# A two-block network on one core: the pooled branch ahead of the gate, a program end in four stores, and a bank given back

## The chip, the cores and the metric

The kernel runs on one core of a Trainium2 chip. The metric is the device time of one execution in microseconds (us); lower is better. The core has a matrix engine (TensorE, PE in the profile; PEld is its weight load), a vector engine (VectorE, DVE), a scalar engine (ScalarE, ACT), GpSimd (POOL) and a queue that issues transfers (SyncE, SP). The chip is trn2.

## The reference

256 tokens of width 1024 pass through two blocks of two layers each, all in fp32. The first block has a layer with a state-space and a gated linear attention mixer, a layer with latent attention, and a SwiGLU network after each. The second block has the layer that is changed here, a convolution layer, and again a SwiGLU network after each; a last RMS norm ends the program. The changed layer (the retention stage) and the end are:

```python
proj = h @ w_in                                  # 1024 -> 5 x 512
q, k, v, g, u = split(proj)                      # four heads of 128; u has four groups of 128
o = retention(rope(q), rope(k), v)               # two chunks of 128 tokens, a state carried over
o = (o - mean(o)) * rsqrt(var(o) + EPS) * ret_norm_g      # per head
ret_out  = silu(g) * o
pool_out = concat(einsum("sc,cd->sd", (moving average of u over 2, 4, 8, 16) - u, pool_w[i])) * pool_scale
h = h + concat([ret_out, pool_out]) @ w_out      # 1024 -> 1024
...
return rms_norm(h, final_norm_g)                 # y = x * rsqrt(mean(x*x) + EPS) * g
```

## The kernel before

All activations stay in SBUF; the weights stream. `weight_plan` cuts them into some 200 chunks of 128 x 2048 fp32 (1 MB), and SP loads them one after another into `raw`, a ring of three. Each fp32 factor of a product is split in two parts that TensorE multiplies at full rate: ACT rounds a chunk into `whi` (`hi(n)`, line 1132), DVE forms the rest in `wlo` (`lo(n)`, line 1629). Both are rings of three. The activations are split in the same way into `ahi` and `alo`, twelve slots of 128 x 256 in the tile `both`. A product is then three matmuls, lines 447 to 449 (`mm3`). `hi(n)` waits for the load and until TensorE is done with chunk n-3; `lo(n)` waits for `hi(n)`; the load of chunk n+3 waits for `lo(n)`; TensorE waits for `lo(n)` before it uses the chunk.

Each engine has its program written out in order. PSUM has eight banks, which TensorE's program claims by name (`claim`): from a ring in turn, or at a given number, and it waits until the bank's last tenant is gone. A bank in `ring.kept` is skipped. In the latent attention stage four banks `mix0` to `mix3` are kept, and only the first three are released; `mix3` is bank 2, so the rings of the later stages skip it.

The retention stage on TensorE (`ret_stage`): five projections i = 0 to 4 (q, k, v, g, u), each of two chunks with 24 matmuls (`moving`, with slots 0 to 3 and 4 to 7 of the activations), with a signal `rpm{i}` at the end; ACT takes each result out of PSUM (`rp{i}.{t}.gone`), g through Silu. Between them lie plain fp32 matmuls: the turns of q and k (line 453), `scores` (lines 933, 940) and, in the middle of the fifth projection, `values` (lines 949, 955). After the fifth projection come the pooled branch (`po`, lines 979 and 981: u times band matrices; ACT copies it out as `yT`; `pw`, line 988: times pool_w; ACT and DVE split it into `phi` and `plo`), two chunks of the output projection that need only the pooled half (`rows_out`, 24 matmuls each), the turn of the normed and gated retention output (`turn_slots(... "roT" ...)`, line 453), which ACT and DVE split into `rhi` and `rlo`, and the last two chunks. DVE forms the retention output meanwhile: out of PSUM and its moments (lines 1645, 1633, 2186, 2190), then, when g is there, the norm and the gate (lines 1639 and 1633, the signals `ro0`, `ro1`).

The program's end: the last chunk gives four sums of 128 x 512 in the order (t, c) = (0,0), (0,1), (1,0), (1,1), where t is the half of the tokens and c that of the columns. DVE adds each to x (`residual`), ACT squares it with a sum, DVE adds the two sums (`sum_squares`), POOL forms the root's inverse `r8.t` (`rstd`: line 2379, then line 2371), and DVE forms x times the inverse times the weights, 128 x 1024 at a time (line 1642), which SP stores (line 426).

Of the kernel before, what the change touches and what calls it, by code (L numbers as in the profile page):

```python
# [40 lines left out]
def weight_plan():  # L41
# [30 lines left out]
    plan += moving("ret_w_in", 0, 2560) + rows("mix_w_out", 4)[2:] + rows("mix_w_out", 4)[:2] + ffn("2")  # L72
# [240 lines left out]
def build(nc, d_x, d_ws, d_cols, d_c0, d_c1, d_c2, d_gkw2, d_poolw, d_rows, d_pos, d_diag, d_out):  # L313
    ctx = ExitStack()
    with ctx:
# [72 lines left out]
        def sp_program(e):  # L388
# [35 lines left out]
            for t in range(2):  # L424
                e.wait_ge(*at(f"end.{t}"))
                e.dma_start(d_out[0, t * P:(t + 1) * P, :], final_x[:, t, :]).then_inc(
                    *sig("sp.out", f"out.{t}", by=16))
            e.wait_ge(*at("out.1"))
# [3 lines left out]
        def pe_program(e):  # L432
# [365 lines left out]
            def mla_stage():  # L798
# [54 lines left out]
                def mix(i):  # L853
# [14 lines left out]
                    if i % 3 == 1 and j:  # L868
                        ring.kept.discard(spots[f"mix{j - 1}"])

# [41 lines left out]
            def ret_stage():  # L912
# [14 lines left out]
                def scores():  # L927
                    for t in range(2):
                        b = claim(f"rs{t}")
# [6 lines left out]
                    b = claim("rst")  # L936
# [7 lines left out]
                def values():  # L944
                    for t in range(2):
                        b = claim(f"bi{t}", keep=True)
# [5 lines left out]
                    b = claim("cross", keep=True)  # L952
# [5 lines left out]

                for i in range(5):
                    bs = [claim(f"rp{i}.{t}", None if i else 2 + t) for t in range(2)]  # L960
# [6 lines left out]
                    moving(key, n + 1, bs, 512, 4, f"rpm{i}", 4 if i == 0 else None)  # L967
# [4 lines left out]
                for name in ("bi0", "bi1", "cross"):  # L972
                    ring.kept.discard(spots[name])
                for i in range(4):
                    b = claim(f"po{i}")
                    if i == 0:
                        e.wait_ge(*at("ru"))
                    bd = T.cst("bands")
                    e.matmul(b[:, 0:256], T.u[:, 0, 128 * i:128 * i + 128], bd[:, 384 * i:384 * i + 256], start=True,
                             stop=False)  # L980
                    e.matmul(b[:, 128:256], T.u[:, 1, 128 * i:128 * i + 128], bd[:, 384 * i + 256:384 * i + 384],
                             start=False, stop=True).then_inc(*sig(key, f"pom{i}"))
                for i in range(4):
                    b = claim(f"pw{i}")
                    e.wait_ge(*at(f"yT{i}"))
                    if i == 0:
                        e.wait_ge(*at("in.pw"))
                    e.matmul(b[:, 0:256], T.pw[:, 128 * i:128 * i + 128], T.yT[:, i, :], start=True,
                             stop=True).then_inc(*sig(key, f"pwm{i}"))
                bs = open_out(4)  # L990
                ring.over = (0, 1, 2, 3)
                for j in range(2):
                    rows_out(key, 4, CHUNK["mix_w_out", j], bs, (4 + 2 * j, 5 + 2 * j),
                             (f"plo{2 * j}", f"plo{2 * j + 1}"), j == 0, False)
                turn_slots(key, "roT", lambda t, j: T.q[:, t, 128 * j:128 * j + 128], 4, "ro1")
                for j in range(2):
                    rows_out(key, 4, CHUNK["mix_w_out", 2 + j], bs, (8 + 2 * j, 9 + 2 * j),
                             (f"rlo{2 * j}", f"rlo{2 * j + 1}"), False, j == 1,
                             (lambda: turn_half("pe.ffn2", 5, 0)) if j else None)
# [124 lines left out]
        def act_program(e):  # L1124
# [348 lines left out]
            def ret_stage():  # L1473
                key, T = "act.ret", ret
                opening(key, 4, "mixer_norm_g", 0, CHUNK["ret_w_in", 1])
                for i, dst in enumerate((T.q, T.k, T.v, T.g, T.u)):
# [11 lines left out]
                    if i:  # L1488
                        hi(n + 3)
                    e.wait_ge(*at(f"rpm{i}"))  # L1490
                    for t in range(2):
                        if i == 0:
                            e.wait_ge(*at(f"r4.{t}"))
                        run(key, f"rp{i}.{t}.gone", dst[:, t, :], bank(f"rp{i}.{t}")[:, :],
                            ACT.Silu if i == 3 else ACT.Copy, scale=st[:, 4 + t:5 + t])
# [12 lines left out]
                for i, name in enumerate(("rq", "rk", "rv", "rg", "ru")):  # L1508
                    tally.value[name] = at(f"rp{i}.1.gone")
                for i in range(4):  # L1510
                    e.wait_ge(*at(f"pom{i}"))
                    run(key, f"yT{i}", T.yT[:, i, :], bank(f"po{i}")[:, 0:256], ACT.Copy)
                    tally.value[f"po{i}.gone"] = at(f"yT{i}")
                for i in range(4):
                    e.wait_ge(*at(f"pwm{i}"))
                    run(key, f"phi{i}", ahi[:, 4 + i, :], bank(f"pw{i}")[:, 0:256], ACT.Copy, scale=col("pool_scale", i))
                for j in range(2):
                    hi(CHUNK["mix_w_out", j] + 2)
                for j in range(2):
                    fill(key, f"roT.{j}", [8 + 2 * j, 9 + 2 * j], [f"rhi{2 * j}", f"rhi{2 * j + 1}"],  # L1520
# [93 lines left out]
            late_squares("act.end", 8)  # L1614

        def dve_program(e):
# [43 lines left out]
            def fill(key, turned, slots, his, los, gains):  # L1662

                for j, slot in enumerate(slots):
# [268 lines left out]
            def ffn_stage(f):  # L1933
# [170 lines left out]
            def ret_stage():  # L2104
# [40 lines left out]

                for i in range(5):
# [33 lines left out]
                ro = T.q  # L2180

# [439 lines left out]
```

## Time and profile before

| what | value |
|---|---|
| median of 3 runs | 1294.75 us (1293.99 to 1295.26) |
| the profiled execution's own time | 1294.03 us |
| its span in the profile | 1292.2 us |
| TensorE (PE) busy | 1277.2 us, 99% |
| VectorE (DVE) busy | 902.9 us, 70% |
| ScalarE (ACT) busy | 703.2 us, 54% |
| GpSimd (POOL) busy | 102.6 us, 8% |
| DMA | 220.44 MB, mean 171 GB/s |
| granted clock of TensorE, mean | 0.998 |

Times in the profile count from the span's start. A row of a timeline gives start, duration, engine, line, operation and operands, and in brackets how long its engine had been idle and what released it. A matmul's duration reaches until its modelled end, so successive matmuls overlap; the distance from start to start is what each adds. A plain fp32 matmul leaves two records.

### The profile page before, as it was taken

Reading aid. Unit: us, or ns where it says so; the run is one execution under the profiler, and the core shown is the slowest. Engines: PE = TensorE matmul, PEld = TensorE weight load, DVE = VectorE, ACT = ScalarE, POOL = GpSimd, SP = SyncE. Lnnn points to the kernel's source line nnn. Section 1 sums busy time; section 2 is a strip of 40 time slices with the busy share of each in tenths; the row PEclk is TensorE's granted clock in tenths of the full one; section 3 lists DMA queues with packets and bytes.
Section 4 is the critical chain, followed back from the end, with each engine's and each line's share of the span. In section 5 each row is a group of like instructions: output and inputs, shape, how many; then the busy total and the mean of one; then the engine's idle time right before and its main releaser. Section 6 shows DMA issues by size and latency. Waiting matters only on the chain.

```text
span 1292.2 us, 17855 instructions
## 1 busy us (share of the span) xinstructions
PE 1277.2 (99%) x7112; PEld 1099.1 (85%) x7112; DVE 902.9 (70%) x1259; ACT 703.2 (54%) x1046; POOL 102.6 (8%) x137
## 2 busy tenths in 40 slices
PE   9999999999999999999999999999999999999997
PEld 8998778888888898888888888888888998888886
DVE  5967565776677675776667856766666997766665
ACT  5865444655555674654545544545446665654553
POOL 1000000000000420000000000000000870000000
PEclk9999999999999999999999999999999999999999
DMA  6543235465564302455545533776554322455551
GB/s 258 187 169 131 101 110 213 141 238 204 211 225 157 131 33 98 159 202 193 185 180 199 214 144 123 268 260 229 194 181 163 131 99 99 163 201 204 196 178 52
DMA packets 31795, 220.44 MB, mean 171 GB/s; under 512 B 3664, under 2 KB 4048, under 8 KB 5984
## 3 DMA queue, kind: packets, MB, share of 16 engines
q1 hardware_dynamic: 31712, 219.29, 47.0%
q8 instruction: 57, 0.93, 0.3%
q14 instruction: 26, 0.21, 0.0%
HBM read 218.23 MB, written 1.05 MB: 170 GB/s over the span
## 4 chain that ended last, share of the span: by engine, by line
PE 97%; DVE 1%; ACT 1%; DMA 1%; issue 0%; POOL 0%; SPq 0%; POOLq 0%; ACTq 0%; DVEq 0%
PE pb L480 24%; PE pb L447 16%; PE pb L449 16%; PE pb L448 16%; PE pb L482 12%; PE pb L453 3%; PE pb L1019 3%; PE pb L547 1%; PE pb L842 1%; PE pb L865 1%; PE pb L549 1%; DMA raw<-d_ws 1%; PE pb L607 1%; PE pb L619 1%; PE pb L1078 0%; PE pb L674 0%
## 5 line engine op out<-in xcount | busy, mean ns | idle before, releaser
L1629 DVE TENSOR_TENSOR wlo<-raw,whi 128x2048 fp32r<-128x2048 f32 (+1 forms) x200 | 444.0, 2220 | 201.2 <-ACT whi L1132 200.8
L480 PE MATMUL pb<-both,whi 128*128 128x512 f32 x1344 | 476.0, 398 | 0.0
L1132 ACT ACTIVATE whi<-raw 128x2048 fp32r<-128x2048 f32 (+1 forms) x196 | 372.1, 1901 | 77.0 <-PE pb L449 69.9
L482 PE MATMUL pb<-both,wlo 128*128 128x256 f32 x1344 | 377.2, 281 | 0.0
L480 PEld LDWEIGHTS pb<-both,whi 128*128 128x128 f32 x1344 | 252.4, 188 | 61.5
L447 PE MATMUL pb<-whi,both 128*128 128x512 f32 (+1 forms) x728 | 286.8, 394 | 1.9 <-DVE both L1642 1.1
L449 PE MATMUL pb<-whi,both 128*128 128x512 f32 (+1 forms) x728 | 282.6, 388 | 0.0
L448 PE MATMUL pb<-wlo,both 128*128 128x512 f32 (+1 forms) x728 | 281.9, 387 | 0.0
L482 PEld LDWEIGHTS pb<-both,wlo 128*128 128x128 f32 x1344 | 253.8, 189 | 1.5
L1135 ACT ACTIVATE arena<-pb 128x256 f32<-128x256 f32 (+1 forms) x236 | 95.4, 416 | 245.2 <-PE pb L482 163.4
L447 PEld LDWEIGHTS pb<-whi,both 128*128 128x128 f32 x728 | 136.8, 188 | 31.4 <-issue 2.3
L449 PEld LDWEIGHTS pb<-whi,both 128*128 128x128 f32 x728 | 136.7, 188 | 29.6
L448 PEld LDWEIGHTS pb<-wlo,both 128*128 128x128 f32 x728 | 137.0, 188 | 25.5
L1633 DVE TENSOR_TENSOR arena<-arena 128x512 f32<-128x512 f32 (+3 forms) x187 | 122.2, 658 | 13.3 <-ACT arena L1135 2.3
L1633 DVE TENSOR_TENSOR arena<-arena,pb 128x256 f32<-128x256 f32 (+2 forms) x193 | 77.0, 421 | 55.1 <-ACT arena L1135 51.5
L2379 POOL TENSOR_SCALAR st<-st 128x2 f32<-128x2 f32 (+2 forms) x22 | 10.0, 453 | 1080.5 <-DVE st L1633 902.9
L1135 ACT ACTIVATE arena<-arena 128x512 f32<-128x512 f32 (+6 forms) x76 | 47.4, 627 | 68.2 <-DVE arena L1633 60.6
L447 PE MATMUL pb<-both,whi 128*128 128x256 f32 (+1 forms) x280 | 80.9, 289 | 0.5 <-DVE both L1642 0.5
L448 PE MATMUL pb<-both,whi 128*128 128x256 f32 (+1 forms) x280 | 79.1, 283 | 0.0
L449 PE MATMUL pb<-both,wlo 128*128 128x256 f32 (+1 forms) x280 | 79.1, 283 | 0.0
L1642 DVE SCALAR_TENSOR_TENSOR both<-pb,cols,both 128x256 fp32r<-128x256 f32 (+1 forms) x101 | 40.1, 457 | 34.0 <-ACT both L1135 34.0
L2371 POOL TENSOR_TENSOR arena<-arena 128x256 f32<-128x256 f32 (+3 forms) x69 | 60.3, 878 | 35.7 <-ACT arena L1135 21.8
(148 smaller groups left out, 1137.0 us busy)
## 6 DMA issues: line engine op xcount, KB each, us to landing
raw<-d_ws SPq DMA_DIRECT2D x195, 1024.0 KB, 4.9
arena<-d_diag SPq DMA_DIRECT2D x5, 1024.0 KB, 7.0
raw<-d_ws SPq DMA_DIRECT2D x3, 768.0 KB, 4.3
arena<-d_c SPq DMA_DIRECT2D x1, 1060.0 KB, 4.9
xt<-d_x SPq DMA_DIRECT2D x2, 512.0 KB, 3.9
raw<-d_ws SPq DMA_DIRECT2D x2, 512.0 KB, 7.0
arena<-d_rows SPq DMA_DIRECT2D x2, 512.0 KB, 4.7
out<-arena SPq DMA_DIRECT2D x2, 512.0 KB, 2.6
```

What stands on the lines that cost most here:

```text
L447: e.matmul(out, lh, rh, start=start, stop=False)
L448: e.matmul(out, lh, rl, start=False, stop=False)
L449: return e.matmul(out, ll, rh, start=False, stop=stop)
L453: return e.transpose(out, a, ident[0:k, 0:k])
L480: e.matmul(b[:, :], wh[:, k, fs], both[:, k, :], start=k == 0, stop=k == 7, skip_group_check=True)
L482: m = e.matmul(b[:, 256:512], wl[:, k, fs], ahi[:, k, :], start=False, stop=k == 7, skip_group_check=True)
L1132: e.activation(split_parts(n)[0], raw_part(n), ACT.Copy).then_inc(*sig("act.hi", f"hi{n}"))
L1135: e.activation(out, a, func, **kw).then_inc(*sig(key, *([name] if name else [])))
L1629: e.tensor_tensor(l[:, a:b], raw_part(n)[:, a:b], f32(h[:, a:b]), ALU.subtract).then_inc(*sig("dve.lo", f"lo{n}"))
L1633: e.tensor_tensor(out, a, b, op).then_inc(*sig(key, *names))
L1642: e.scalar_tensor_tensor(out=out, in0=a, scalar=s, in1=b, op0=op0, op1=op1).then_inc(*sig(key, *names))
L2371: e.tensor_tensor(out, a, b, op).then_inc(*sig(key, *names))
```

## The change

Six edits:

1. The weight plan loads the chunks of u before those of g.
2. In the attention stage `mix3`'s bank is released after its last use.
3. The retention stage projects u fourth and g fifth. The band matmuls (`bands`) run behind `values` in the middle of the fifth projection, in two banks for two groups each instead of four banks; ACT copies them out in two operations of 128 x 512 instead of four of 128 x 256. `pooled` (pool_w) runs after another quarter of that projection's matmuls. The banks are given by number.
4. The pooled half now goes to activation slots 8 to 11 and the retention half to 4 to 7. ACT and DVE split the pooled half before the fifth projection's end; DVE forms the retention output and its moments before `lo(n+3)`, the low part of the second output chunk.
5. The turn of the retention output runs ahead of the last 6 of the 24 matmuls of the second pooled output chunk.
6. At the end DVE multiplies x by the norm's weights for three quarters of the result as soon as x is there (`gained`); ACT then multiplies these by the inverse root, and DVE does the fourth quarter as before. SP stores four quarters of 256 KB instead of two halves of 512 KB.

```diff
-    plan += moving("ret_w_in", 0, 2560) + rows("mix_w_out", 4)[2:] + ...
+    plan += moving("ret_w_in", 0, 1536) + moving("ret_w_in", 2048, 512) + moving("ret_w_in", 1536, 512) + ...
# SP, end
-            for t in range(2):
-                e.wait_ge(*at(f"end.{t}"))
-                e.dma_start(d_out[0, t * P:(t + 1) * P, :], final_x[:, t, :])...
+            for t, c in ((0, 0), (0, 1), (1, 0), (1, 1)):
+                e.wait_ge(*at(f"end.{t}{c}"))
+                e.dma_start(d_out[0, t * P:(t + 1) * P, half(c)], final_x[:, t, half(c)])...
# PE, attention stage, mix(i)
+                    if i == 11:
+                        ring.kept.discard(spots["mix3"])
# PE, retention stage
+                def bands():
+                    for i in range(4):
+                        if i % 2 == 0:
+                            b = claim(f"po{i // 2}", 4 + i // 2)
+                        e.wait_ge(*at("ru"))
...
+                def pooled():
+                    for i in range(4):
+                        if i % 2 == 0:
+                            b = claim(f"pw.{i // 2}", 2 + i // 2)
+                            e.wait_ge(*at(f"yT{i // 2}"))
...
                 for i in range(5):
...
                     if i == 4:
                         values()
-                    moving(key, n + 1, bs, 512, 4, f"rpm{i}", 4 if i == 0 else None)
+                        bands()
+                    moving(key, n + 1, bs, 512, 4, f"rpm{i}", 4 if i == 0 else None, pooled if i == 4 else None)
...
                 for j in range(2):
-                    rows_out(key, 4, CHUNK["mix_w_out", j], bs, (4 + 2 * j, 5 + 2 * j), ..., j == 0, False)
-                turn_slots(key, "roT", ..., 4, "ro1")
+                    rows_out(key, 4, CHUNK["mix_w_out", j], bs, (8 + 2 * j, 9 + 2 * j), ..., j == 0, False,
+                             (lambda: turn_slots(key, "roT", ..., 4, "ro1")) if j else None)
# ACT, retention stage
-                for i, dst in enumerate((T.q, T.k, T.v, T.g, T.u)):
+                for i, dst in enumerate((T.q, T.k, T.v, T.u, T.g)):
...
                     if i:
                         hi(n + 3)
+                    if i == 4:
+                        for j in range(2):
+                            e.wait_ge(*at(f"pom{j}"))
+                            run(key, f"yT{j}", T.yT[:, 2 * j:2 * j + 2, :], cut(bank(f"po{j}")[:, :], 2), ACT.Copy)
+                        for j in range(2):
+                            fill(key, f"pw.{j}", [8 + 2 * j, 9 + 2 * j], ...)
# DVE, retention stage: the retention output, its moments and the pooled splits, moved into the loop
                 for i in range(5):
                     lo(n + 2)
...
+                    if i == 4:
+                        outputs()
                     lo(n + 3)
...
-                e.wait_ge(*at("rp3.1.gone"))
+                e.wait_ge(*at("rp4.1.gone"))
# DVE and ACT, end
+            def gained(t, c):
+                e.wait_ge(*at(f"x8.{t}{c}"))
+                tt("dve.end", [f"xg{t}{c}"], final_x[:, t, half(c)], xt[:, t, half(c)], final_g[:, half(c)], ALU.mult)
...
                     residual(key, s, 0, (0,))
+                    if f == 3:
+                        e.wait_ge(*at("in.fg"))
+                        gained(0, 0)
...
                     residual(key, s, 0, (1,))
+                    if f == 3:
+                        gained(0, 1)
...
+            gained(1, 1)
             sum_squares("dve.end", 8, 1)
-            for t in range(2):
-                e.wait_ge(*at(f"r8.{t}"))
-                stt("dve.end", [f"end.{t}"], final_x[:, t, :], xt[:, t, :], st[:, 4 + t:5 + t], final_g, ALU.mult, ALU.mult)
+            e.wait_ge(*at("r8.1"))
+            stt("dve.end", ["end.10"], final_x[:, 1, half(0)], xt[:, 1, half(0)], st[:, 5:6], final_g[:, half(0)], ...)
# ACT
+            for t, c in ((0, 0), (0, 1), (1, 1)):
+                e.wait_ge(*at(f"xg{t}{c}"))
+                e.wait_ge(*at(f"r8.{t}"))
+                run("act.end", f"end.{t}{c}", final_x[:, t, half(c)], final_x[:, t, half(c)], ACT.Copy, scale=st[:, 4 + t:5 + t])
```

## Rows read from the trace of the kernel before

**Rows 1.** The page: the span, and the shares of the chain by engine.

```profile
span 1292.2 us, 17855 instructions
...
PE 97%; DVE 1%; ACT 1%; DMA 1%; issue 0%; POOL 0%; SPq 0%; POOLq 0%; ACTq 0%; DVEq 0%
```

**Rows 2.** Waits of TensorE, whole span, the largest: total us, times, longest.

```profile
PE pb L447 <- DVE both L1642: 1.6, 2, 1.1
```

**Rows 3.** Timeline of PE, retention stage, around its two gaps.

```profile
766.53 0.39 PE L449 MATMUL pb<-whi,both 128*128 128x512 f32 x1
768.37 0.67 PE L979 MATMUL pb<-arena 128*128 128x256 f32 x2 [1.45 <-ACT arena L1135]
...
771.06 1.89 PE L988 MATMUL pb<-arena 128*128 128x256 f32 x8
773.05 0.47 PE L447 MATMUL pb<-whi,both 128*128 128x512 f32 x1
...
784.06 1.03 PE L453 MATMUL pb<-c,arena 128*128 128x128 f32 x8
786.20 0.47 PE L447 MATMUL pb<-whi,both 128*128 128x512 f32 x1 [1.10 <-DVE both L1642]
```

**Rows 4.** Timeline of PE: a turn, then 24 matmuls, up to the next group.

```profile
744.17 1.03 PE L453 MATMUL pb<-c,arena 128*128 128x128 f32 x8
744.96 0.48 PE L447 MATMUL pb<-whi,both 128*128 128x512 f32 x1
...
750.50 1.95 PE L933 MATMUL pb<-arena 128*128 128x128 f32 x16
```

**Rows 5.** Timeline of ACT, retention stage.

```profile
758.89 1.91 ACT L1132 ACTIVATE whi<-raw 128x2048 fp32r<-128x2048 f32 x1 [3.11 <-PE pb L449]
766.96 1.26 ACT L1135 ACTIVATE arena<-pb,st 128x512 f32<-128x512 f32 x2 [6.16 <-PE pb L449]
...
784.70 1.57 ACT L1135 ACTIVATE both<-pb,cols 128x256 fp32r<-128x256 f32 x4 [3.90 <-PE pb L453]
```

**Rows 6.** Timeline of DVE, retention stage.

```profile
760.83 2.29 DVE L1629 TENSOR_TENSOR wlo<-raw,whi 128x2048 fp32r<-128x2048 f32 x1 [2.73 <-ACT whi L1132]
...
767.55 0.38 DVE L2190 BATCH_NORM_AGGREGATE arena<-arena 128x2 f32<-128x6 f32 x4
...
773.90 1.11 DVE L1639 TENSOR_SCALAR arena<-arena 128x128 f32<-128x128 f32 x4
...
776.80 0.69 DVE L1633 TENSOR_TENSOR arena<-arena 128x512 f32<-128x512 f32 x1
...
785.57 1.66 DVE L1642 SCALAR_TENSOR_TENSOR both<-pb,cols,both 128x256 fp32r<-128x256 f32 x4 [2.45 <-ACT both L1135]
```

**Rows 7.** Timeline of all engines at the program's end.

```profile
1283.36 0.19 POOL L2379 TENSOR_SCALAR st<-st 128x1 f32<-128x1 f32 x1 [178.23 <-DVE st L1633]
...
1285.08 0.60 ACT L1135 ACTIVATE pb<-xt 128x512 f32<-128x512 f32 x1 [0.45 <-DVE xt L1633]
...
1285.91 1.28 DVE L1642 SCALAR_TENSOR_TENSOR arena<-xt,st,arena 128x1024 f32<-128x1024 f32 x1
1286.09 1.16 POOL L2379 TENSOR_SCALAR st<-st 128x1 f32<-128x1 f32 x1 [1.90 <-DVE st L1633]
...
1287.91 1.28 DVE L1642 SCALAR_TENSOR_TENSOR arena<-xt,st,arena 128x1024 f32<-128x1024 f32 x1 [0.72 <-POOL st L2371]
```

**Rows 8.** The stores' issue times (ns), by source line.

```profile
L426 SPq DMA_DIRECT2D out<-arena x2: 343/346/348, 1287.2 to 1289.2; - x2
```

**Rows 9.** Busy time by stretch; the last figure is GB/s moved.

```profile
1290.00:1291.00 1.00, 0.00 (x0) 0.00 (x0) 0.00 (x0) 0.00 (x0) 0.00 (x0) 0.50 0.95 389
```

**Rows 10.** DMA issues of the page: times, KB each, us to landing.

```profile
raw<-d_ws SPq DMA_DIRECT2D x195, 1024.0 KB, 4.9
...
out<-arena SPq DMA_DIRECT2D x2, 512.0 KB, 2.6
...
arena<-d_c SPq DMA_DIRECT2D x1, 160.0 KB, 2.4
```

More of the change, by code:

```diff
@@ L71, in weight_plan @@
     plan += rows("w_o", 4) + ffn("1")
-    plan += moving("ret_w_in", 0, 2560) + rows("mix_w_out", 4)[2:] + rows("mix_w_out", 4)[:2] + ffn("2")
+    plan += moving("ret_w_in", 0, 1536) + moving("ret_w_in", 2048, 512) + moving("ret_w_in", 1536, 512) + rows("mix_w_out", 4)[2:] + rows("mix_w_out", 4)[:2] + ffn("2")
     plan += stationary("pw1", 0, 2048)
@@ L928, in scores @@
                     for t in range(2):
-                        b = claim(f"rs{t}")
+                        b = claim(f"rs{t}", 6 + t)
                         e.wait_ge(*at("rkh1"))
@@ L935, in scores @@
                         m.then_inc(*sig(key, f"rsm{t}"))
-                    b = claim("rst")
+                    b = claim("rst", 2)
                     e.wait_ge(*at("kd"))
@@ L945, in values @@
                     for t in range(2):
-                        b = claim(f"bi{t}", keep=True)
+                        b = claim(f"bi{t}", 6 + t)
                         e.wait_ge(*at(f"Ms{t}"))
@@ L951, in values @@
                         m.then_inc(*sig(key, f"bim{t}"))
-                    b = claim("cross", keep=True)
+                    b = claim("cross", 2)
                     e.wait_ge(*at("sta"))
@@ L971, in ret_stage @@
                         scores()
[L972 to L989, printed above, removed]
                 bs = open_out(4)
@@ L1494, in ret_stage @@
                         run(key, f"rp{i}.{t}.gone", dst[:, t, :], bank(f"rp{i}.{t}")[:, :],
-                            ACT.Silu if i == 3 else ACT.Copy, scale=st[:, 4 + t:5 + t])
+                            ACT.Silu if i == 4 else ACT.Copy, scale=st[:, 4 + t:5 + t])
                     if i == 0:
@@ L1507, in ret_stage @@
                         tally.value["rst.gone"] = at("sta")
-                for i, name in enumerate(("rq", "rk", "rv", "rg", "ru")):
+                for i, name in enumerate(("rq", "rk", "rv")):
                     tally.value[name] = at(f"rp{i}.1.gone")
[L1510 to L1516, printed above, removed]
                 for j in range(2):
@@ L2144, in rotate, with moments, outputs @@
                     tt(key, [name], r4[:, :, 64:128], r4[:, :, 64:128], tmp4, ALU.add)
+                ro = T.q
+                def moments(t):
+                    own()
+                    for h in range(4):
+                        i = 4 * t + h
+                        e.bn_stats(T.bst[:, 6 * i:6 * i + 6], ro[:, t, 128 * h:128 * h + 128]).then_inc(*sig(key))
+                    own()
+                    for h in range(4):
+                        i = 4 * t + h
+                        e.bn_aggr(T.mv[:, 2 * i:2 * i + 2], T.bst[:, 6 * i:6 * i + 6]).then_inc(*sig(key, f"mv{t}"))
+                def outputs():
+                    e.wait_ge(*at("bim0"))
+                    own()
+                    copy(key, ["bi0.gone"], ro[:, 0, :], bank("bi0")[:, :])
+                    moments(0)
+                    e.wait_ge(*at("crossm"))
+                    tt(key, ["cross.gone"], cut(ro[:, 1, :], 4), cut(bank("cross")[:, :], 4),
+                       bc(T.cst("qdec"), [P, 4, 128], 2), ALU.mult)
+                    e.wait_ge(*at("bim1"))
+                    own()
+                    tt(key, ["bi1.gone"], ro[:, 1, :], ro[:, 1, :], bank("bi1")[:, :], ALU.add)
+                    moments(1)
+                    for j in range(2):
+                        fill(key, f"pw.{j}", [8 + 2 * j, 9 + 2 * j], [f"phi{2 * j}", f"phi{2 * j + 1}"],
+                             [f"plo{2 * j}", f"plo{2 * j + 1}"], [col("pool_scale", 2 * j), col("pool_scale", 2 * j + 1)])
                 for i in range(5):
@@ L2355, in dve_program @@
             ffn_stage(3)
+            gained(1, 1)
             sum_squares("dve.end", 8, 1)
[L2357 to L2360 removed]
+            e.wait_ge(*at("r8.1"))
+            stt("dve.end", ["end.10"], final_x[:, 1, half(0)], xt[:, 1, half(0)], st[:, 5:6], final_g[:, half(0)], ALU.mult,
+                ALU.mult)
         def pool_program(e):
```

64 lines of the change are left out of this document (28 added, 36 removed).

## The prediction

> **What bounds the kernel now.** I read the page first. The span is 1292.2 us and 97% of the chain that ended last is TensorE [rows 1]: the program is a queue of matmuls, and only what removes matmuls, a gap between them, or the tail behind the last one can change the time. The change removes no matmul (it moves 8 plain fp32 products of line 979/981 and 4 of line 988). So I read the waits of TensorE over the whole span next. They are few: the largest entry holds 1.6 us in two times, the longer 1.1 [rows 2], and the next is a single one of 1.45 [rows 3]. Then I looked up where these lie. Both long ones are in the retention stage [rows 3]: the first before the band matmuls, which wait until ACT has taken u out of PSUM (ACT's 1.26 us for two halves [rows 5]), and the second behind the turn of the retention output, where the next matmul needs ACT's and DVE's split. Last I read the program's end [rows 7], where TensorE is done and a chain of small steps and two stores remains. No wait of TensorE for a load of weights shows, so the stream of weights doesn't bind.
>
> **The size of the two gaps.** The idle times in brackets count from a modelled end; I take distances from start to start. 24 matmuls take 750.50 - 744.96 = 5.54 us, 0.23 each, and the turn of 8 records takes 744.96 - 744.17 = 0.79 [rows 4]. First gap: 768.37 - 766.53 = 1.84, less the 0.23 of a matmul: 1.61 us lost. Second gap: 786.20 - 784.06 = 2.14, less 0.79: 1.35 us lost [rows 3].
>
> **Edit by edit.** *u before g, and the band matmuls in the middle of the fifth projection.* u is now out of PSUM two chunks' work earlier, before `values` even starts, so the wait for it is gone: -1.61. Plain fp32 matmuls between two runs of split ones cost nothing extra beyond what they cost before: the number of switches stays three (values and bands together, pooled, the turn), so the matmul work is the same. I now write the new order in the times of the old trace. `values` ended at 761.2; bands take 771.06 - 768.37 = 2.69 [rows 3], to 763.9; a quarter of the projection, 12 of its second chunk's 24 matmuls, takes 2.8, to 766.7; then `pooled`, which needs `yT`. ACT's two copies (0.60 each for 128 x 512 [rows 7]) follow at about 762.8 and 764.1, since its `hi(n+3)` runs from 758.89 to 760.80 [rows 5]; they end at 764.7, 2 us before they are needed. Pooled takes at most 1.99 [rows 3], to 768.6; the last 12 matmuls end at 771.4 (all by start to start). If the cover of 2 us is gone, each further us costs one.
>
> *The deferred low part.* DVE now does the retention output and moments (from 763.12 to 767.93, 4.8 us [rows 6]) and the pooled splits before `lo(n+3)`. The first begins when the values are there, about 759.6, and ends at 764.4; then DVE waits for pooled and ACT's `phi`. Four splits by ACT take 1.57 [rows 5] and DVE's 1.66 [rows 6]; the last pooled bank is ready at 768.8, so `phi` ends at 769.8 and `plo` at 770.7. `lo(n+3)` takes 2.29 [rows 6], to 773.0. It used to end at 763.1. TensorE asks for it at the second output chunk: 771.4 + 5.5 = 776.9. 3.9 us of cover. What waits behind it on other queues: SP's load of chunk n+6, which then lands at 773.0 + 4.9 [rows 10] = 777.9, and ACT's `hi` of that chunk must anyway wait until TensorE is done with n+3, at about 783. SP's next load waits for a still later low part, so nothing else is held. Cost: 0.
>
> *The gate last.* ACT takes g after 771.6: 1.26 [rows 5], to 772.9. DVE's norm and gate of both halves took from 773.90 to 777.49, 3.6 us [rows 6]; they now run from 773.0 to 776.6. Before, they lay under the pooled output chunks too. The turn asks for them at 776.9 + 18 x 0.23 = 781.0. 4.4 us of cover; cost 0. The table of ScalarE's functions is no issue: between 690 and 830 the timeline of ACT has none loaded, though a sine, copies and Silu run in the stage.
>
> *The turn ahead of 6 matmuls.* Before, from the turn's start to the first matmul that uses it were 2.14 us [rows 3]. Now 0.79 of turn and 6 x 0.23 = 1.38 of matmuls lie between: 2.17, if ACT and DVE are free. ACT is (its `hi` of chunk n+5 runs 777.1 to 779.0). DVE's low part of it follows, 779.0 to 781.3, and the first split is due 1.51 after the turn's start [rows 3, 6], at 782.5. So the wait is just covered, by 0.03 us for the first slot and more for the second: -1.35, of which up to 0.3 may stay. Both sides for this term: -1.35 and 0.
>
> *The weight plan, the bank release and the banks by number.* Two pairs of equal chunks change places. The released bank changes which numbers the ring gives. I followed every claim: the tightest is the first pooled bank, whose tenant `cross` is read by DVE at 762.3 and asked for at 766.7. No other has less than 4 us. Cost 0 either way.
>
> Retention stage: -1.61 - 1.35 = -3.0.
>
> *The end.* Before, the last matmul's sum is added, squared (1285.08 [rows 7]), and POOL's first step starts at 1286.09. It takes 1.16 us, where the same step for the other half took 0.19. In those 1.16 us DVE ran a 1.28 us product of two SBUF tiles, and POOL's step ends 0.06 after it [rows 7]. In the new order DVE runs none then: the first half's result is ACT's, and DVE's last early product (128 x 512, 0.69 [rows 6]) fits before ACT's sum is there. So POOL's step takes 0.19: -0.97. The rest of the way from POOL's first step to DVE is 1287.91 - 1287.25 = 0.66, so DVE starts at 1286.94. It has 512 columns instead of 1024: between 0.64 and 0.75 instead of 1.28 (a proportional half, and with the fixed part kept), so the third quarter is ready at 1287.7 instead of a last half at 1289.19. ACT is free at 1285.85 and does three quarters at 0.6 each: 1286.45, 1287.05, 1287.65.
>
> The Trainium skill ("GPSIMD Engine Reference", section 1, Specifications) says that GpSimd shares its SBUF interfaces with VectorE and contends with vector instructions that have two SBUF inputs. Without that rule the 1.16 would be POOL's own, and the end would gain 0.97 less; the two rows for the same operation, 0.19 and 1.16, speak for it.
>
> *The stores.* From the last result (1289.19) to the span's end were 3.0 us, of which 512 KB at 389 GB/s [rows 9] are 1.35. Now the last two quarters are issued at 1287.7 and, one issue of 0.35 later [rows 8], at 1288.05; together they are the same 512 KB, so the end is about 1287.7 + 3.0 = 1290.7 instead of 1292.2: -1.5. The bounds: a store row is now 2 KB instead of 4 KB, and no row has exactly that. The nearest small transfer is the 160 KB load in 2.4 us [rows 10]; with the 1.25 us that a 512 KB store (2.6 us to landing) had beside its data, that is 142 GB/s, at which the last two quarters take 3.7 instead of 1.35: the end would lose 0.9. On the other side, if only the last quarter's 0.67 counted, the gain is 1.9 (issue at 1288.05). I take 1.5: 2 KB is nearer to 4 KB than that load's 1.25 KB is, and the early two quarters are gone by then.
>
> The Trainium skill ("DMA: Bandwidth & Descriptors", section Bandwidth) says to batch transfers to 1 MiB, and measures lower rates for smaller ones; that rule speaks against four stores. It is the third rival below.
>
> **Sum.** 3.0 + 1.5 = 4.5 us off the profiled execution's 1294.03: 1289.5. That execution lay 0.7 below the median of the runs, so I state 1290.2 for the median.
>
> **Rivals.** (1) *The turn's wait stays*, because DVE's low part of chunk n+5 runs later than I place it and holds the splits, or ACT and DVE answer slower: the gain is 1.61 + 1.5 = 3.1, 1291.6. For it: a cover of 0.03. Against: both engines have been free for over a us.
> (2) *The gain is given back downstream.* The loads and splits of the next network stage then wait and the gap reappears there, leaving the end's part only: 1293.2. Against it: the largest wait of TensorE over the whole span is the one at the turn [rows 2], and none is for a load or a low part of weights.
> (3) *The stores are slow.* With the bound above the end gives -0.9 to +0.5 instead of 1.5; the middle is 3.0 - 0.2 = 2.8 off, 1291.9, at worst 1292.7. POOL's step staying at 1.16 falls here too: the end's gain is then 0.5, 1291.2.
> (4) *Slower: the deferred low part.* `lo(n+3)` sits behind DVE's wait for `phi`, and TensorE's second output chunk behind it. From 776.9 on each us is one us lost; it must be 3.9 late before it costs, and 3.9 + 4.5 = 8.4 before the whole is slower. With 10 us the time is 1296.4. Against: every term between has a row, and they give 773.0.
>
> **Chances and range.** Forecast 0.71; (1) 0.10; (2) 0.04; (3) 0.12; (4) 0.03. The forecast's own spread is 1289.3 to 1291.0. The range for 8 in 10 takes in (1) and the near part of (3): 1289.0 to 1292.0. A measurement of this kernel can tell about 0.2%, 2.6 us, from no change; that is a time below 1292.15. Faster by that: the forecast, (1) and most of (3), 0.88. Within: the rest of (3) and (2), 0.09. Slower: (4), 0.03.
>
> **What would show it.** In the trace after: no idle time before the band matmuls, which follow `values` at once; at most 0.3 us before the first matmul that uses the turn; the last square at 1282.1 instead of 1285.08; POOL's last line 2379 at 0.19 us; four stores, the last issued about 3.0 us after that square's start instead of 4.1; span 1287.7. Wrong would be: a gap of TensorE at the second output chunk (then (4)), at the turn (then (1)), in the next stage (then (2)), or a longer time from the last result to the end than 3.0 us (then (3)).

## The result and the profile after

The changed kernel takes 1289.34 us (median of 5 runs, 1289.13 to 1289.48) against 1294.15 us of the kernel before, run beside it: 4.8 us less. The ratio is 0.996, with a 95% interval of 0.9946 to 0.9975. The forecast was 1290.2, range 1289.0 to 1292.0. It was counted from the median of three runs before, 1294.75; the five runs before give 1294.15, so 0.6 us of the 0.9 between forecast and measurement are in that starting point and not in the gain. The profiled execution took 1289.23 us with a span of 1287.5 us, 4.7 less than [rows 1].

The page of the changed kernel, span and chain:

```profile
span 1287.5 us, 17862 instructions
...
PE 98%; DVE 1%; ACT 1%; issue 0%; POOL 0%; DVEq 0%; ACTq 0%
```

TensorE still makes the chain. Its waits over the whole span (total us, times, longest):

```profile
PE pb L572 <- DVE arena L1717: 1.2, 1, 1.2
PE pb L447 <- ACT arena L1146: 0.7, 1, 0.7
PE pb L447 <- DVE both L1659: 0.7, 1, 0.7
```

The first and the third are in the first 30 us of the program. Neither long wait of [rows 2, 3] is left in the retention stage. The timeline of PE there, to be held against [rows 3]:

```profile
760.46 1.06 PE L957 MATMUL pb<-arena 128*128 128x128 f32 x8
761.36 0.60 PE L968 MATMUL pb<-arena 128*128 128x256 f32 x2
...
763.90 0.48 PE L447 MATMUL pb<-whi,both 128*128 128x512 f32 x1
...
766.72 1.89 PE L982 MATMUL pb<-arena 128*128 128x256 f32 x8
768.25 0.58 PE L447 MATMUL pb<-whi,both 128*128 128x512 f32 x1
768.67 0.40 PE L448 MATMUL pb<-wlo,both 128*128 128x512 f32 x1
...
780.70 1.03 PE L453 MATMUL pb<-c,arena 128*128 128x128 f32 x8
781.49 0.48 PE L447 MATMUL pb<-whi,both 128*128 128x512 f32 x1
...
792.50 1.03 PE L453 MATMUL pb<-c,xt 128*128 128x128 f32 x8
```

The bands (line 968 now) follow the values (957) at once, pooled (982) stands inside the fifth projection, the turn (780.70) inside the second pooled chunk, and no row has a wait in brackets. The last row is the turn that opens the next stage. Before, the same turn started at 795.82: the stage ends 3.3 us earlier.

ACT and DVE in the same stretch, to be held against [rows 5, 6]:

```profile
762.87 0.60 ACT L1146 ACTIVATE arena<-pb 128x512 f32<-128x512 f32 x1 [2.02 <-PE pb L970]
764.18 0.60 ACT L1146 ACTIVATE arena<-pb 128x512 f32<-128x512 f32 x1 [0.71 <-PE pb L970]
767.78 1.71 ACT L1146 ACTIVATE both<-pb,cols 128x256 fp32r<-128x256 f32 x4 [3.00 <-PE pb L982]
771.37 1.27 ACT L1146 ACTIVATE arena<-pb,st 128x512 f32<-128x512 f32 x2 [1.89 <-PE pb L449]
```

```profile
768.65 1.74 DVE L1659 SCALAR_TENSOR_TENSOR both<-pb,cols,both 128x256 fp32r<-128x256 f32 x4 [4.18 <-ACT both L1146]
770.31 2.28 DVE L1646 TENSOR_TENSOR wlo<-raw,whi 128x2048 fp32r<-128x2048 f32 x1
...
775.58 0.70 DVE L1650 TENSOR_TENSOR arena<-arena 128x512 f32<-128x512 f32 x1
...
782.21 1.66 DVE L1659 SCALAR_TENSOR_TENSOR both<-pb,cols,both 128x256 fp32r<-128x256 f32 x4 [1.09 <-ACT both L1146]
```

The band results are out of PSUM at 764.8, 1.9 us before line 982 asks. The deferred low part ends at 772.6 (forecast 773.0), and TensorE comes to that chunk at about 776.6. The gated output is ready at 776.3 (forecast 776.6), the turn asks at 780.7.

The program's end, all engines but TensorE, to be held against [rows 7]:

```profile
1279.93 0.19 POOL L2409 TENSOR_SCALAR st<-st 128x1 f32<-128x1 f32 x1 [178.26 <-DVE st L1650]
...
1281.61 0.60 ACT L1146 ACTIVATE pb<-xt 128x512 f32<-128x512 f32 x1 [0.41 <-DVE xt L1650]
1281.61 0.69 DVE L1650 TENSOR_TENSOR arena<-xt,arena 128x512 f32<-128x512 f32 x1
...
1282.24 2.01 ACT L1146 ACTIVATE arena<-arena,st 128x512 f32<-128x512 f32 x3
...
1282.61 0.19 POOL L2409 TENSOR_SCALAR st<-st 128x1 f32<-128x1 f32 x1 [1.86 <-DVE st L1650]
...
1282.97 2.12 SPq L426 DMA_DIRECT2D out<-arena  x4
1283.47 0.75 DVE L1659 SCALAR_TENSOR_TENSOR arena<-xt,st,arena 128x512 f32<-128x512 f32 x1 [0.95 <-POOL st L2401]
```

GpSimd's step takes 0.19 us for both halves, where the second took 1.16 in [rows 7]. The last two quarters are ready at 1283.47 + 0.75 = 1284.22 (DVE) and 1282.24 + 2.01 = 1284.25 (ACT). The stores by source line, and the busy time by stretch (the last figure is GB/s):

```profile
L426 SPq DMA_DIRECT2D out<-arena x4: 332/346/459, 1283.0 to 1284.6; - x4
```

```profile
1283.00:1284.00 1.00, 0.00 (x0) 0.00 (x0) 0.53 (x1) 1.00 (x2) 0.43 (x1) 0.90 0.18 72
1284.00:1285.00 1.00, 0.00 (x0) 0.00 (x0) 0.22 (x1) 0.25 (x1) 0.00 (x0) 0.50 1.00 373
1285.00:1286.00 1.00, 0.00 (x0) 0.00 (x0) 0.00 (x0) 0.00 (x0) 0.00 (x0) 0.50 1.03 387
1286.00:1287.00 1.00, 0.00 (x0) 0.00 (x0) 0.00 (x0) 0.00 (x0) 0.00 (x0) 0.50 0.57 217
```

The four stores move 373 and 387 GB/s in the full stretches, without a pause from about 1283.8 to 1286.6; the 389 of [rows 9] are of a stretch in which the DMA engines were 95% busy. From the last results to the span's end are 3.2 us; before they were 3.1 (3.21 and 3.05 with the spans unrounded, 1287.45 and 1292.25).

**How the runs are compared.** The executions differ by up to 0.7 us before the stage is reached, mostly in waits of the first 30 us (this kernel waits 1.2 and 0.7 there; another run of the same code up to that point waits 1.2 and 1.4). So each trace is cut at two rows of TensorE: the turn of k in the fourth projection (line 453 at 744.2, [rows 4]) and the turn that opens the next stage. *Stage* is the distance between them. *Tail* is from the start of the last matmul to the span's end, where the end is taken unrounded from the trace (1292.25 us for the kernel before, 1287.45 for the changed one), since the spans as printed would put up to 0.05 us into it. The stretch between stage and tail is 488.0 to 488.2 us in every trace.

| kernel | median us, against before run beside it | span | stage | tail |
|---|---|---|---|---|
| before | 1294.1 to 1294.2 | 1292.2 | 51.65 | 8.32 |
| changed | -4.81 | 1287.5 | 48.28 | 6.99 |
| e1, end alone | -1.35 | 1290.8 | 51.68 | 6.99 |
| e2, old end | -3.27 | 1289.4 | 48.27 | 8.32 |
| e13, before with u fourth | -1.53 | 1290.4 | 49.99 | 8.31 |
| e5, turn last | -3.28 | 1288.8 | 49.58 | 6.99 |
| e6, pooled last | -4.02 | 1288.6 | 49.22 | 6.98 |
| e8, low part first | -4.88 | 1287.4 | 48.27 | 7.00 |
| e7, no release | -3.00 | 1289.2 | 49.90 | 6.98 |
| e14, no release, bank 3 | -4.67 | 1287.6 | 48.27 | 6.99 |
| e3, two stores | -3.90 | 1288.2 | 48.28 | 7.52 |
| e4, late product | -4.47 | 1287.6 | 48.27 | 7.26 |
| e10, weights in PSUM | -4.74 | 1287.4 | 48.28 | 6.99 |
| e12, other end | -4.68 | 1287.6 | 48.27 | 6.88 |

Ratios with their intervals stand with the experiments. Between two kernels a median settles differences from about half a us; smaller ones are read from the stage and the tail.

### The profile page after: what moved, and what is told of

It is laid out like the page before. It is cut to its first block, busy times and chain, and to the rows that moved or that the text cites. A ratio compares the mean times of both kernels' runs of the same rounds, so it can differ in the third digit from the quotient of the medians.

```text
span 1287.5 us, 17862 instructions
## 1 busy us (share of the span) xinstructions
PE 1276.3 (99%) x7112; PEld 1098.8 (85%) x7112; DVE 903.2 (70%) x1261; ACT 705.3 (55%) x1047; POOL 101.6 (8%) x137
## 4 chain that ended last, share of the span: by engine, by line
PE 98%; DVE 1%; ACT 1%; issue 0%; POOL 0%; DVEq 0%; ACTq 0%
PE pb L480 24%; PE pb L447 16%; PE pb L449 16%; PE pb L448 16%; PE pb L482 12%; PE pb L453 3%; PE pb L1030 3%; PE pb L547 1%; PE pb L842 1%; PE pb L865 1%; PE pb L549 1%; PE pb L607 1%; PE pb L572 1%; PE pb L619 1%; PE pb L1089 0%; PE pb L674 0%
## 5 line engine op out<-in xcount | busy, mean ns | idle before, releaser
L1146 ACT ACTIVATE both<-arena 128x256 fp32r<-128x256 f32 (+1 forms) x104 | 37.1, 397 | 47.5 <-DVE arena L1650 47.4
```

What stands on the lines that cost most here:

```text
L1146: e.activation(out, a, func, **kw).then_inc(*sig(key, *([name] if name else [])))
```

## The experiments

**e1 and e2: the two parts alone.** e1 is the kernel before with all of the change's edits at the end; e2 is the changed kernel with the end of before.

> The kernel before with the edits of the program's end alone (early products with the norm's weights, ACT's three quarters, four stores). Theory (the parts add, the end is worth 1.2 us as the two traces read): span 1292.2 - 1.2 = 1291.0, time about 1292.9, from the last matmul's start to the span's end 6.9 us instead of 8.1. Rival (the end is worth the 1.5 us of the prediction, and the traces' 1.2 is an accident of that execution): span 1290.7. Rival (the end's gain needs the earlier stage's changes): span 1292.2. In all, the gaps of TensorE in the retention stage are those of before.

> The changed kernel with the old program end. Theory: the retention stage alone is worth 3.4 to 3.5 us (1.61 before the bands, 1.35 at the turn, and 0.35 behind the pooled matmuls that the prediction left inside their length): span 1288.7 to 1288.8, time about 1290.6. Rival (the retention stage is worth the 3.0 of the prediction, the rest belongs elsewhere): span 1289.2.

e1: 1292.84 us, ratio 0.9988 (0.9979 to 0.9997); the tail 6.99 instead of 8.32, the stage as before. e2: 1290.92 us, ratio 0.9974 (0.9964 to 0.9984); the stage 48.27, the tail as before. The parts add: 1.35 + 3.27 = 4.6 of 4.8. By the traces the stage gives 3.4 and the end 1.3; the forecast had 3.0 and 1.5. The span of e2 is 0.6 over what its theory gives; 0.5 of that is a late start of this execution (its turn of k at 744.64, in the kernel before at 744.17).

**e13: u fourth, nothing else.**

```diff
 # the kernel before
-    moving("ret_w_in", 0, 2560)
+    moving("ret_w_in", 0, 1536) + moving("ret_w_in", 2048, 512) + moving("ret_w_in", 1536, 512)
-    for i, dst in enumerate((T.q, T.k, T.v, T.g, T.u)):
+    for i, dst in enumerate((T.q, T.k, T.v, T.u, T.g)):
-    e.wait_ge(*at("rp3.1.gone"))      # DVE, ahead of the gate
+    e.wait_ge(*at("rp4.1.gone"))
```

> The kernel before with one edit: u is projected fourth and g fifth; bands, pooled, turn, banks, slots and the program's end stay as before. Theory (the three waits of the stage are separate): the first one, 1.61 us, goes and the other two stay: span 1292.2 - 1.6 = 1290.6, and from the turn in the fourth projection to the last turn of the stage 50.0 us instead of 51.65. Rival (the wait moves on to the copies of the band results, which now stand behind Silu of g on ACT): a wait of about 1 us before the pooled matmuls, and 51.0.

1292.53 us, ratio 0.9987 (0.9978 to 0.9996); the stage 49.99, 1.66 shorter. The first wait is gone and no other takes its place, although the band matmuls stand where they stood. Its timelines of PE and PEld:

```profile
766.28 0.39 PE L449 MATMUL pb<-whi,both 128*128 128x512 f32 x1
766.51 0.59 PE L979 MATMUL pb<-arena 128*128 128x256 f32 x2
```

```profile
771.08 0.19 PEld L447 LDWEIGHTS pb<-whi,both 128*128 128x128 f32 x1 [0.47 <-ACT both L1135]
```

So for this wait the order of the projections suffices, and the new place of the bands adds nothing to it; what that place does is let the pooled matmuls run inside the projection, and no run tries it by itself. The second fence shows a wait that I had not priced: the weight load behind the pooled matmuls stands still for 0.47 us until the pooled result has been split.

**e5: the turn behind all 24 matmuls.**

```diff
-                             (lambda: turn_slots(key, "roT", ..., 4, "ro1")) if j else None)
+                             )
+                turn_slots(key, "roT", ..., 4, "ro1")
```

> The changed kernel with the turn of the retention output behind all 24 matmuls of the second pooled chunk again, instead of ahead of the last 6. Theory: the 6 matmuls (1.38 us) are what hides ACT's and DVE's answer, so the wait of 1.35 us comes back: span 1287.5 + 1.35 = 1288.9, and the distance from the turn's start to the next matmul is 2.1 us again. Rival (the wait went since ACT and DVE are free earlier now, whatever the turn's place): span 1287.5 to 1287.8.

1290.91 us, ratio 0.9972 (0.996 to 0.9983); the stage is 1.30 longer. The timeline of PE:

```profile
781.91 1.03 PE L453 MATMUL pb<-c,arena 128*128 128x128 f32 x8
784.05 0.47 PE L447 MATMUL pb<-whi,both 128*128 128x512 f32 x1 [1.10 <-DVE both L1658]
```

2.14 us from turn to matmul, to the hundredth what it was [rows 3]. It is the time that ACT and DVE take to answer; that they are free earlier does not shorten it here, and the 6 matmuls behind the turn hide it.

**e6: pooled behind the fifth projection.**

```diff
-                    moving(key, n + 1, bs, 512, 4, f"rpm{i}", ..., pooled if i == 4 else None)
+                    moving(key, n + 1, bs, 512, 4, f"rpm{i}", ...)
+                    if i == 4:
+                        pooled()
```

> The changed kernel with the pooled matmuls (times pool_w) behind the fifth projection's last matmul instead of in its middle; the bands stay where they are. Theory (before, the first output chunk waited 0.35 us for the first split of the pooled result, a wait that no row in brackets shows): that wait comes back, span 1287.5 + 0.35 = 1287.9, and from the first pooled matmul's start to the second split matmul behind them are 2.3 us instead of 1.95. Rival (the 0.35 us are the matmuls' own cost and depend on what stands around them): no change beyond 0.1 us, span 1287.5.

1290.17 us, ratio 0.9966 (0.9954 to 0.9979); the stage is 0.94 longer, more than the 0.35 of the theory and far from the rival's nothing. PE:

```profile
769.50 1.89 PE L982 MATMUL pb<-arena 128*128 128x256 f32 x8
772.07 0.47 PE L447 MATMUL pb<-whi,both 128*128 128x512 f32 x1 [0.68 <-DVE both L1661]
772.37 0.40 PE L448 MATMUL pb<-wlo,both 128*128 128x512 f32 x1
```

2.57 us between the first two, where the changed kernel has 1.53. So a wait of the kind that I had missed does come back. The same stretch in the kernel before was 1.99 [rows 3], and its timelines of PE and PEld go on so:

```profile
773.36 0.39 PE L448 MATMUL pb<-wlo,both 128*128 128x512 f32 x1
```

```profile
773.02 0.19 PEld L447 LDWEIGHTS pb<-whi,both 128*128 128x128 f32 x1 [0.47 <-ACT both L1135]
```

1.99 - 1.53 = 0.46. Not all of it is won: in the changed kernel the next matmul follows 0.42 us after the first (768.25 to 768.67), elsewhere 0.31. Counted to that second matmul the three kernels have 2.30 (before), 1.95 (changed) and 2.87 (e6), so the gain there is 0.35, and e6's 0.92 over the changed kernel is its 0.94 of the stage. That e6 waits about 0.6 more than before, I put down to its signals: it tells ACT of two groups at a time, the kernel before of each. That part was not tried by itself.

**e8: the low part first.**

```diff
-                    if i == 4:
-                        outputs()
                     lo(n + 3)
+                    if i == 4:
+                        outputs()
```

> The changed kernel with the low part of the second pooled chunk's weights ahead of the retention output and its moments on VectorE, as before, instead of behind them. Theory (3.9 us of cover): no change, span 1287.5 within 0.2, no new wait of TensorE; the low part starts near 761 instead of 770.3, and the outputs then still end before the pooled result arrives. Rival (the order was what made room for something that TensorE waits for, such as the bank of the cross product): a wait of TensorE in the middle of the fifth projection and a span above 1287.8.

1289.2 us, ratio 0.9962 (0.995 to 0.9975); stage and tail as in the changed kernel. DVE in that run:

```profile
760.72 2.29 DVE L1646 TENSOR_TENSOR wlo<-raw,whi 128x2048 fp32r<-128x2048 f32 x1 [2.73 <-ACT whi L1143]
...
768.49 1.74 DVE L1659 SCALAR_TENSOR_TENSOR both<-pb,cols,both 128x256 fp32r<-128x256 f32 x4 [0.67 <-ACT both L1146]
```

Either order of DVE fits before the splits at 768.5. The stage is 48.27 here and 48.28 in the changed kernel: the deferral costs nothing and gives nothing.

**e7 and e14: the bank.** e7 takes the release of `mix3`'s bank out of the changed kernel. e14 does too, and gives the first of the two scores another bank:

```diff
 # e7 and e14
-                    if i == 11:
-                        ring.kept.discard(spots["mix3"])
 # e14 alone
-                        b = claim(f"rs{t}", 6 + t)
+                        b = claim(f"rs{t}", 3 + 4 * t)
```

> The changed kernel without the release of the attention stage's bank: the ring of the retention stage skips bank 2 again, so four projections and the turns of q and k get other banks; bands and pooled keep theirs. Theory (no bank is waited for): span 1287.5 within 0.2, stage length 48.3 as with the release. Rival (the explicit banks rest on the release, for instance a projection that lands in a bank whose reader is late): a wait of TensorE of 0.5 us or more in the stage.

> The changed kernel without the release of the attention stage's bank, as in the run that came out 1.7 us slower, but with the first of the two scores given bank 3 instead of 6. Theory (the release matters by one collision alone: without it the ring puts the second half of u's projection in bank 6, and the scores, given bank 6 by number, wait for ACT to read it): with another free bank the wait of 1.35 us before line 933 is gone and the span is 1287.5 within 0.2, the stage 48.3 from the turn in the fourth projection to the last turn. Rival (the release is needed for other banks too, or one bank fewer costs by itself): the span stays above 1288.5 or another wait of TensorE shows.

e7: 1291.06 us, ratio 0.9978 (0.9969 to 0.9986); the stage is 1.62 longer. Its timelines of ACT and PE show why:

```profile
750.72 1.26 ACT L1144 ACTIVATE arena<-pb,st 128x512 f32<-128x512 f32 x2 [3.00 <-PE pb L449]
```

```profile
752.04 2.05 PE L933 MATMUL pb<-arena 128*128 128x128 f32 x16 [1.35 <-ACT arena L1144]
```

The scores wait until ACT has read the fourth projection out of PSUM: without the release the ring, which skips bank 2, puts that projection in banks 5 and 6, and the scores have bank 6 by number. e14: 1289.4 us, ratio 0.9964 (0.9951 to 0.9978), the stage 48.27. With bank 3 the wait is gone and the release is worth nothing.

**e3: two stores.** Each store of 512 KB waits for both its quarters.

```diff
-            for t, c in ((0, 0), (0, 1), (1, 0), (1, 1)):
-                e.wait_ge(*at(f"end.{t}{c}"))
-                e.dma_start(d_out[0, t * P:(t + 1) * P, half(c)], ...
+            for t in range(2):
+                for c in range(2):
+                    e.wait_ge(*at(f"end.{t}{c}"))
+                e.dma_start(d_out[0, t * P:(t + 1) * P, :], final_x[:, t, :])...
```

> The changed kernel with two stores of 512 KB, each when both its quarters are ready, instead of four of 256 KB. Theory (the output's 1 MB moves at about 380 GB/s and nothing else, so it ends 2.75 us after the first store's data begin; the earlier first quarter is what counts): the first half is ready 0.6 to 0.7 us later than the first quarter, so the span is 1287.5 + 0.5 = 1288.0, 0.4 to 0.7 longer. Rival (small stores of 2 KB rows cost what they save, as a batching rule would have it): span 1287.2 to 1287.5, no longer than with four.

1290.18 us, ratio 0.9972 (0.9962 to 0.9983); the tail is 0.5 longer. Issue times and the two full stretches:

```profile
L427 SPq DMA_DIRECT2D out<-arena x2: 344/346/347, 1283.8 to 1284.5; - x2
```

```profile
1285.00:1286.00 1.00, 0.00 (x0) 0.00 (x0) 0.00 (x0) 0.00 (x0) 0.00 (x0) 0.50 1.00 406
1286.00:1287.00 1.00, 0.00 (x0) 0.00 (x0) 0.00 (x0) 0.00 (x0) 0.00 (x0) 0.50 1.02 414
```

The larger stores move about 8% faster in full stretches (406 and 414 GB/s against 373 and 387). The first is issued 0.65 us later, counted from the last matmul (unrounded 3.17 against 2.51 us behind it); the later start weighs more. The Trainium skill ("DMA: Bandwidth & Descriptors", section Bandwidth) asks for batches of 1 MiB for the rate's sake; in rate the traces agree in sign, by this 8%. In time, at this program's end, four stores are 0.5 us better.

**e4 and e10: what holds GpSimd.** In e4 the last early product runs while GpSimd forms the root. e10 does the same with the norm's weights copied to PSUM first, so that this product has one input in SBUF.

```diff
 # e4
-            gained(1, 1)
             sum_squares("dve.end", 8, 1)
+            gained(1, 1)
 # e10, DVE; ACT has copied final_g[:, half(1)] to banks[0]
+            tt("dve.end", ["xg11"], final_x[:, 1, half(1)], xt[:, 1, half(1)], banks[0][:, :], ALU.mult)
```

> The changed kernel with the last early product (128 x 512, both inputs in SBUF) behind the sum of squares instead of ahead of it, so that it runs on VectorE while GpSimd forms the root. Theory (GpSimd's step is held by a vector instruction with two SBUF inputs): line 2379's successor (the tensor_scalar on st) takes 0.6 to 0.7 us instead of 0.19, and the last store is ready 0.4 to 0.5 us later: span 1287.9 to 1288.0. Rival (the 1.16 us of before were the step's own): 0.19 us or 1.16 us in both kernels, whatever VectorE does; span 1287.5.

> As the run before (the product behind the sum), but the norm's weights for it are first copied to a PSUM bank by ACT, so that the product has one SBUF and one PSUM input. Theory (only two SBUF inputs hold GpSimd): GpSimd's step takes 0.19 us again although VectorE runs a product of the same size beside it; span 1287.5. Rival (any vector instruction beside it holds it): the step takes 0.6 to 0.7 us and the span is 1287.9 to 1288.0.

e4: 1289.61 us, ratio 0.9964 (0.9952 to 0.9977), the tail 0.27 longer. e10: 1289.34 us, ratio 0.9962 (0.995 to 0.9975), the tail as in the changed kernel. The medians can't tell them apart; the rows do. e4, then e10:

```profile
1282.28 0.69 DVE L1650 TENSOR_TENSOR arena<-xt,arena 128x512 f32<-128x512 f32 x1
1282.45 0.56 POOL L2409 TENSOR_SCALAR st<-st 128x1 f32<-128x1 f32 x1 [1.86 <-DVE st L1650]
...
1283.74 0.72 ACT L1146 ACTIVATE arena<-arena,st 128x512 f32<-128x512 f32 x1 [0.34 <-POOL st L2401]
```

```profile
1282.37 0.68 DVE L1653 TENSOR_TENSOR arena<-xt,pb 128x512 f32<-128x512 f32 x1
1282.54 0.19 POOL L2413 TENSOR_SCALAR st<-st 128x1 f32<-128x1 f32 x1 [1.86 <-DVE st L1653]
```

The product has the same size and stands at the same place in both. With two SBUF inputs GpSimd's step lasts until it is over (1283.01 against 1282.97); with one in PSUM it takes its 0.19. The Trainium skill ("GPSIMD Engine Reference", section 1, Specifications) names vector instructions with two SBUF inputs among what contends with GpSimd; the traces agree, with 0.56 us against 0.19. The expectation for e4 had 0.4 to 0.5 us on the end and 0.27 was measured. The hold was 0.37, and the last result comes 0.36 later behind the last matmul (4.15 instead of 3.79 us), but 0.1 comes back: from there to the span's end e4 has 3.1 us instead of 3.2, and its DMA engines pause, as its busy time shows:

```profile
1285.00:1286.00 1.00, 0.00 (x0) 0.00 (x0) 0.00 (x0) 0.00 (x0) 0.00 (x0) 0.50 0.76 283
```

**e12: another end.** VectorE forms the first quarter in one step as soon as the first root is there, e10's product follows the sum, and the low part is first as in e8. It is the one version meant to beat the changed kernel.

```diff
-                        gained(0, 0)
+            e.wait_ge(*at("r8.0"))
+            stt("dve.end", ["end.00"], final_x[:, 0, half(0)], xt[:, 0, half(0)], st[:, 4:5], final_g[:, half(0)], ...)
             sum_squares("dve.end", 8, 1)
```

> The changed kernel with another end: VectorE forms the first quarter in one step as soon as the first half's root is there (instead of the early product and ACT's scaling), the product of the fourth quarter runs beside GpSimd with the norm's weights in PSUM, and the low part of the second pooled chunk is ahead of the retention output. Theory (the output's 1 MB binds from the first store's data on): the first quarter is ready 0.5 to 0.6 us earlier, but the last two can't be, and with their own 1.35 us of data the end moves 0.1 to 0.3 us: span 1287.2 to 1287.4, time about 1289.1. Rival (the last quarters' own readiness and landing set the end): no change, 1287.5.

1289.38 us, ratio 0.9964 (0.995 to 0.9978); the tail is 0.11 shorter, which no median shows. Its stores and two stretches:

```profile
L426 SPq DMA_DIRECT2D out<-arena x4: 332/346/432, 1282.5 to 1284.9; - x4
```

```profile
1284.00:1285.00 1.00, 0.00 (x0) 0.00 (x0) 0.45 (x1) 0.48 (x1) 0.00 (x0) 0.79 0.75 281
1285.00:1286.00 1.00, 0.00 (x0) 0.00 (x0) 0.00 (x0) 0.00 (x0) 0.00 (x0) 0.50 0.68 258
```

Counted from the last matmul, the first quarter is issued 0.7 us earlier (1.80 instead of 2.51 us behind it), and the DMA engines are no longer full. The last results come where they came, 3.79 us behind it, and the way from there to the end is 3.1 us instead of 3.2. So my theory that the 1 MB binds from the first store on holds for the 0.1 us that it gives, the low edge of what I expected, and for no more: beyond that the end follows the last two quarters, as the rival has it.

## Why the prediction came out as it did

**The direction, the place and the two long waits hold.** The time fell by 4.8 us where 4.5 were forecast, and none of the rivals took place: no wait of TensorE at the turn, none in the next stage, none at the deferred chunk, and the end lost 0.2 us of its gain, not all. One mechanism was missing, a third wait behind the pooled matmuls, and two terms came out at other sizes, the stage and the end.

**The wait for u: -1.61.** e13 measures 1.66 for it alone. The prediction moved two things at once here, the order of the projections and the place of the bands; the order alone suffices.

**The turn: -1.35.** e5 gives 1.30 back. The margin was forecast at 0.03 us and worked out from start to start, and it held: neither a matmul nor a weight load behind the turn at 780.70 has a wait in brackets.

**The step that failed: the pooled matmuls.** The prediction took the distance 771.06 to 773.05 as pooled's length, "at most 1.99", and so carried a wait along as if it were work. From the first of the eight records to the next matmul are 1.53 without a wait, and 0.46 was the wait for the first split, a third gap in the stage. The stage gained 3.4 instead of 3.0: 3.37 - 1.66 - 1.30 leaves 0.41 for it (0.35 by the distance to the second matmul), and e6 shows that a wait returns there when pooled loses its cover. The waits of PE don't list it; the row of PEld does, with 0.47. An upper bound is fit for the cost of a moved step, but what it hides is part of the gain.

**The released bank: "cost 0 either way" holds only in part.** In the change as made the release costs nothing, and that is what I had followed claim by claim. I did not follow the claims without it. Given the banks that the change fixes by number, leaving it out costs 1.6 us (e7), by one collision (e14).

**The deferred low part, the gate, the bands' copies: 0 each.** The times worked out, 773.0, 776.6 and 764.7, were measured at 772.6, 776.3 and 764.8; e8 shows the order on DVE indifferent.

**GpSimd's step: -0.97.** It fell from 1.16 to 0.19, and e4 and e10 show the cause. It is the largest part of what the end gives.

**The end: -1.5, measured -1.3.** The last results were forecast 2.6 us after the last square's start and came 2.6 after (1284.25 - 1281.61); the last issue was forecast 3.0 after and came 3.0 after. What was off is the way from the last results to the end: 3.2 us instead of 3.0. The prediction let the last 512 KB begin on idle engines, "the early two quarters are gone by then"; in the trace the data run without a pause from the first quarter to the last. Where the engines do pause, in e4 and e12, the way is 3.1, so this queue costs 0.1 us; most of the rest is that the row before has 3.05, not 3.0. The lower bound, 142 GB/s for small rows, was far too low: 2 KB rows moved at 373 to 387 GB/s.

The two misses, 0.4 more in the stage and 0.2 less at the end, cancel in part; that the total came closer than the stage's term is luck.

## What to carry to other kernels

Where one engine is 99% busy, look for its few waits, and look in the row of its weight loads as well as in that of its matmuls: a distance that is read as work can hold a wait. A latency through two other engines is hidden by work placed between the producer and its reader; in e5, without that work, the engines' earlier freedom did not help. When buffers are given by number beside a ring that skips some, follow the claims with and without each edit: two edits that cost nothing together can cost 1.6 us apart.

## What the runs showed of the hardware

A GpSimd step on a 128x1 column took 0.19 us alone, 1.16 beside a 1.28 us vector product of two SBUF inputs, 0.56 beside one of 0.69, and 0.19 beside one of 0.68 with an input in PSUM: in the two that were held it ends 0.04 to 0.06 us after the vector instruction. So a small step on the path that sets the end can be freed by the place of an operand.

Stores of 128 rows of 2 KB moved at 373 to 387 GB/s and those of 4 KB at 406 to 414 (389 in the kernel before, with the DMA engines 95% busy). A store of 256 KB landed in 2.0 to 2.4 us, one of 512 KB in 2.6 with no other beside it, and in 2.7 and 3.3 in e3, where the two overlap.
